# Seven products for eight in the down projection of a two-layer encoder kernel

**Profiler page.** One profiled execution on the slowest core, in us unless ns is written; L12 is line 12 of the kernel. 1 busy time (PEld: TensorE's weight loads), 2 busy tenths in 40 slices (PEclk: granted clock), 3 DMA queues, 4 the chain that ended last, 5 costly groups with the idle time before them and its releaser, 6 DMA issues.

```text
span 1786.0 us, 29514 instructions
## 1 busy us (share of the span) xinstructions
PE 1726.1 (97%) x12913; PEld 1417.9 (79%) x12913; DVE 953.3 (53%) x1260; ACT 766.3 (43%) x1181; POOL 181.0 (10%) x183
## 2 busy tenths in 40 slices
PE   7998899899999999999999999999999999999999
PEld 6877777778888788888887887668887788888887
DVE  5477666446353566425644445975434456634552
ACT  5243554536553444314433235864654434412440
POOL 2001322130100000000000221540010000000000
PEclk9999999999999999999999999999999999999999
DMA  7210000142322232332222222003431233232331
GB/s 249 83 47 1 4 4 27 51 169 101 118 94 61 81 95 95 109 103 72 95 96 94 94 93 71 1 1 118 142 118 48 71 94 95 94 118 71 95 106 60
DMA packets 96444, 149.26 MB, mean 84 GB/s; under 512 B 3479, under 2 KB 50170, under 8 KB 96314
## 3 DMA queue, kind: packets, MB, share of 16 engines
q1 hardware_dynamic: 94727, 142.29, 24.3%
q0 software_dynamic: 1296, 4.95, 0.9%
q10 hardware_dynamic: 291, 0.12, 0.0%
HBM read 145.25 MB, written 2.10 MB: 82 GB/s over the span
## 4 chain that ended last, share of the span: by engine, by line
PE 85%; DVE 6%; ACT 5%; issue 2%; DMA 2%; POOL 1%; POOLq 0%; SPq 0%; DVEq 0%; ACTq 0%
PE PS L372 70%; PE PS L1648 1%; DVE SS L1941 1%; PE PS L1617 1%; PE PS L960 1%; PE PS L686 1%; DVE WLO L338 1%; PE PS L1111 1%; PE PS L1073 1%; ACT WHI L332 1%; DVE AT L1953 1%; PE PS L1772 1%; PE PS L1792 1%; PE PS L1097 1%; DMA WRAW<-ab_w_in 1%
## 5 line engine op out<-in xcount | busy, mean ns | idle before, releaser
L338 DVE TENSOR_TENSOR WLO<-WRAW,WHI 128x2048 fp32r<-128x2048 f32 (+2 forms) x130 | 292.2, 2250 | 434.3 <-ACT WHI L332 434.3
L332 ACT ACTIVATE WHI<-WRAW 128x2048 fp32r<-128x2048 f32 (+1 forms) x131 | 246.5, 1882 | 398.3 <-PE PS L372 368.8
L372 PE MATMUL PS<-HIS,WHI 128*128 128x512 f32 x856 | 334.0, 390 | 3.7 <-DVE LOS L2116 2.1
L372 PE MATMUL PS<-HIS,WLO 128*128 128x512 f32 x856 | 333.1, 389 | 0.0
L372 PE MATMUL PS<-LOS,WHI 128*128 128x512 f32 x856 | 333.0, 389 | 0.0
L372 PE MATMUL PS<-WHI,HIS 128*128 128x512 f32 x608 | 240.5, 396 | 0.1
L372 PE MATMUL PS<-WLO,HIS 128*128 128x512 f32 x608 | 237.2, 390 | 0.0
L372 PE MATMUL PS<-WHI,LOS 128*128 128x512 f32 x608 | 237.0, 390 | 0.0
L372 PEld LDWEIGHTS PS<-HIS,WHI 128*128 128x128 f32 x856 | 160.6, 188 | 38.5 <-issue 5.0
L372 PEld LDWEIGHTS PS<-LOS,WHI 128*128 128x128 f32 x856 | 160.7, 188 | 33.3 <-issue 0.2
L372 PEld LDWEIGHTS PS<-HIS,WLO 128*128 128x128 f32 x856 | 160.7, 188 | 33.3
(11 more groups left out here) (310 smaller groups left out, 2391.0 us busy)
## 6 DMA issues: line engine op xcount, KB each, us to landing
WRAW<-ffn_w_up SPq DMA_DIRECT2D x88, 512.0 KB, 4.7
WRAW<-ffn_w_down SPq DMA_DIRECT2D x20, 1024.0 KB, 5.0
WRAW<-cross_wkv SPq DMA_DIRECT2D x16, 1024.0 KB, 5.0
WRAW<-diff_w_in SPq DMA_DIRECT2D x12, 1024.0 KB, 5.1
WRAW<-ab_w_in SPq DMA_DIRECT2D x10, 1024.0 KB, 6.1
WRAW<-cross_wq SPq DMA_DIRECT2D x8, 1024.0 KB, 5.1
WRAW<-cross_wo SPq DMA_DIRECT2D x8, 1024.0 KB, 5.0
X<-x SPq DMA_DIRECT2D x8, 512.0 KB, 5.2
```

Of the source, the lines that this page charges most:

```text
L332: A.e.activation(part(WHI[place(i)], i), part(WRAW[i % 2], i), ACT.Copy).then_inc(S("w_hi"), 1)
L338: V.e.tensor_tensor(part(WLO[place(i)], i), part(WRAW[i % 2], i), part(WHI[place(i)], i).bitcast(F32), ALU.subtract).then_inc(S("w_lo"), 1)
L372: mm = e.matmul(o, l, r, start=(si == 0 and kk == 0 and q == 0), stop=(si == len(steps) - 1 and kk == nk - 1 and q == 2))
```

**Old kernel.**

| | us |
|---|---|
| median of 3 runs | 1786.89 |
| lowest, highest | 1784.51, 1788.04 |
| the profiled execution | 1787.84 |
| its span | 1786.0 |
| TensorE matmul busy | 1726.1 (97%) |
| VectorE busy | 953.3 (53%) |
| ScalarE busy | 766.3 (43%) |
| GpSimd busy | 181.0 (10%) |

**Task.**

```python
def conv_gated_ffn(h, w_up, conv_w, conv_b, w_down):
    u = h @ w_up                                  # (512, 5632)
    u_pad = jnp.pad(u, ((0, 0), (pad, pad), (0, 0)))
    u = conv_b + sum(u_pad[:, j:j + seq] * conv_w[j] for j in range(CONV_WIDTH))
    gate, val = jnp.split(u, 2, axis=-1)
    return (jax.nn.silu(gate) * val) @ w_down     # (512, 2816) @ (2816, 1024)
...
        x = x + conv_gated_ffn(rms_norm(x, ffn_norm[l]), ffn_w_up[l], ffn_conv_w[l],
                               ffn_conv_b[l], ffn_w_down[l])
```

**Patch.** The 512 x K by K x 1024 down product of each half is cut into 2 x 2 blocks (256 tokens, K/2, 512 columns) and computed as seven block products in place of eight, with sums and differences of the blocks of the activations and of the weights. The products are accumulated in PSUM where the scheme lets them share, and the residual gets seven sums of 256 tokens by 512 columns. GpSimd makes four differences of weight blocks for each pair of row tiles while the up product runs, stores them in DRAM, and they are loaded from there whole, as the other weights are. GpSimd also makes four sums of activation blocks for each group of the up product. ScalarE and VectorE split each operand just ahead of its product. The norm after the first layer is done by other functions, because the residual is finished in another order.

```diff
+    SEVEN = (((0, 0), 0, 4, True, 0, 0), (0, 1, 6, True, 1, 1), (1, 0, 4, False, 0, 1), ((1, 1), 1, 6, False, 0, 1),
+             (2, 0, 4, False, 1, 1), ((1, 0), 1, 2, True, 0, 0), (3, 0, 4, False, 1, 0))
...
+    def seven_pe(T, name, up):
+        e = T.e
+        w, k0, n, i0 = seven[name]
+        for q, (_, part_of, bank, fresh, _, _) in enumerate(SEVEN):
+            if q >= 2:
+                e.wait_ge(*at(name, "slo", q - 1))
+                e.wait_ge(*at(name, "ev", q - 1))
...
+            for p, (a0, a1) in enumerate(((0, 3), (3, n))):
+                i = i0 + 2 * q + p
+                if q < 2:
+                    e.wait_ge(*at(up, "slo", 2 * a1 - 1 + q))
+                e.wait_ge(S("w_lo"), i + 1)
+                for t in range(2):
+                    for m in range(a0, a1):
+                        for r, (wt, ht) in enumerate(((WHI, SHI), (WHI, SLO), (WLO, SHI))):
+                            mm = e.matmul(PS[:, bank + t, :], ht[part_of][:, m, t * P:t * P + P],
+                                          wt[place(i)][:, m - a0, :], start=(fresh and m == 0 and r == 0),
+                                          stop=(m == n - 1 and r == 2), skip_group_check=not fresh)
+                mm.then_inc(sem(name, "done"), 1)
...
+    def seven_act(A, name, up):
+        n, i0 = seven[name][2:]
+        for q in range(7):
+            split_hi(A, i0 + 2 * q + 3)
+            if q == 1:
+                A.e.wait_ge(*at(up, "sdif", 4 * n))
+            if 1 <= q < 6:
+                seven_operand_act(A, name, q)
+            split_hi(A, i0 + 2 * q + 4)
+
+    def seven_dve(V, name):
+        i0 = seven[name][3]
+        for q in range(7):
+            if q >= 1:
+                seven_sum_dve(V, name, q - 1)
+            split_lo(V, i0 + 2 * q + 3)
+            if 1 <= q < 6:
+                seven_operand_dve(V, name, q)
+            split_lo(V, i0 + 2 * q + 4)
+        seven_sum_dve(V, name, 6)
+
+    def seven_sums_pool(G, up, gi):
...
+        e.wait_ge(*at(up, "g", 2 * gi + 2))
+        e.tensor_tensor(x(4), x(2), x(3), ALU.add).then_inc(sem(up, "sdif"), 1)
+        e.tensor_tensor(x(2), x(0), x(2), ALU.subtract).then_inc(sem(up, "sdif"), 1)
+        e.wait_ge(*at(up, "slo", 2 * gi + 2))
+        e.tensor_tensor(x(4), x(4), x(0), ALU.subtract).then_inc(sem(up, "sdif"), 1)
+        e.wait_ge(*at(up, "sdif", 4 * gi + 3))
+        e.tensor_tensor(x(0), x(1), x(4), ALU.subtract).then_inc(sem(up, "sdif"), 1)
...
+    def seven_weights_pool(G, name, m):
+
+        e = G.e
+        r = RW2[m % 2]
+        e.wait_ge(S(f"pool_in{m % 2}"), pair_level[name, m])
+        if diff_level[name, m] > 16:
+            e.wait_ge(S("stored"), diff_level[name, m] - 16)
+        for k, (to, x, y) in enumerate(((0, r[:, 0, 512:], r[:, 0, 0:512]), (2, r[:, 1, 512:], r[:, 0, 512:]),
+                                        (1, r[:, 1, 512:], DW[:, 0, :]), (3, r[:, 1, 0:512], DW[:, 1, :]))):
...
+            e.tensor_tensor(DW[:, to, :], x, y, ALU.subtract).then_inc(sem(name, "wdif"), 1)
+        e.wait_ge(*at(name, "wdif", 4 * m + 4))
+        e.dma_start(diff[name][:, m].rearrange("d q n -> q d n"), DW[:, :, :]).then_inc(S("stored"), 16)
+        if m + 2 < seven[name][2]:
+            load_pair(e, name, m + 2)
...
@@ def up_act
             else:
-                A.e.wait_ge(*at(name, "g", 2 * gi + b - 1))
-                A.e.activation(GHI[2 * gi + b - 2][:, :], SG[b - 2][:, :], ACT.Copy).then_inc(sem(name, "hi"), 1)
+
+                if b == 2:
+                    A.e.wait_ge(*at(name, "g", 2 * gi + 1))
+                else:
+                    A.e.wait_ge(*at(name, "sdif", 4 * gi + 1))
+                A.e.activation(SHI[b - 2][:, gi, :], GX[:, (0, 4)[b - 2], gi, :], ACT.Copy).then_inc(sem(name, "hi"), 1)
...
@@ tensor_program
-                gemm_pe(T, f"dn{l}{h}", ghi, glo, operand=lambda k, l=l, h=h: at(f"up{l}{h}", "lo", k))
+                seven_pe(T, f"dn{l}{h}", f"up{l}{h}")
...
@@ vector_program
-                if (l, h) == (0, 1):
-
-                    side("dn01", residual_and_norm_dve(V, "dn01", "n1", close=True), gemms["dk"][0][0][0][0] + 1)
-                else:
-                    side(f"dn{l}{h}", add_residual(V, f"dn{l}{h}"))
+                seven_dve(V, f"dn{l}{h}")
+            if l == 0:
+                norm_halves_dve(V, "n1")
...
-            for g in range(2):
-                for t in range(NT):
-                    e.wait_ge(*at("dn11", "ev", NT * g + t + 1))
-                    e.dma_start(out[0, t * P:t * P + P, g * 512:g * 512 + 512], X[:, t, g * 512:g * 512 + 512])\
-                        .then_inc(S("stored"), 16)
-            e.wait_ge(S("stored"), 16 * 2 * NT)
+                if i in first_weights:
+                    name = first_weights[i]
+                    e.wait_ge(S("stored"), diff_level[name, seven[name][2] - 1])
+                    for q in range(2):
+                        load_weights(e, name, q)
+
+            for t, c, done in ((0, 1, 4), (1, 1, 5), (0, 0, 6), (1, 0, 7)):
+                e.wait_ge(*at("dn11", "ev", done))
+                for i in range(2 * t, 2 * t + 2):
+                    e.dma_start(out[0, i * P:i * P + P, c * 512:c * 512 + 512], X[:, i, c * 512:c * 512 + 512])\
+                        .then_inc(S("rows_in0"), 16)
+            e.wait_ge(S("rows_in0"), 32 + 16 * 2 * NT)
```

More of the change, by code:

```diff
@@ L194, in build @@
     EX = [sb(f"EX{i}", [P, XH, MEM], R0 + 57344 + 4096 * i) for i in range(2)]
[L196 to L200, removed]
+    FB = 118784
+    GX = sb("GX", [P, 5, 6, 256], FB)
+    SHI = [sb(f"SHI{i}", [P, 6, 256], FB + 30720 + 12288 * i, F32R) for i in range(2)]
+    SLO = [sb(f"SLO{i}", [P, 6, 256], FB + 36864 + 12288 * i, F32R) for i in range(2)]
+    CG = [sb(f"CG{i}", [P, SEQ], FB + 55296 + 2048 * i) for i in range(2)]
+    CV = [sb(f"CV{i}", [P, SEQ], FB + 59392 + 2048 * i) for i in range(2)]
+    SG = [sb(f"SG{i}", [P, SEQ], FB + 63488 + 2048 * i) for i in range(2)]
+    PW = [sb(f"PW{i}", [P, 6, 512], o) for i, o in enumerate((FB + 67584, FB + 79872, 16384, FB + 55296))]
+    PW_PLACE = (0, 1, 2, 3, 0, 1, 3)
+    RW2 = [sb(f"RW2{i}", [P, 2, D], FB + 67584 + 8192 * i) for i in range(2)]
+    DW = sb("DW", [P, 4, 512], FB + 83968)
+    XN1 = sb("XN1", [P, NT, D], FB + 43008)
+    SQH = sb("SQH", [P, 512], FB + 24576)
     TOKK = sb("TOKK", [P, NT, D], R0)
@@ L228, in build @@
     used_at = {}
-    gemms = {}
-    raw_level = []
+    gemms, gemm_order = {}, []
+    raw_level, raw_slot = [], []
+    seven, seven_piece, diff = {}, {}, {}
     slot_total = [0, 0]
@@ L245, in gemm @@
             pieces, nk, i = groups[gi], min(4, k1 - k), len(plan)
-            slot_total[i % 2] += 16 * len(pieces)
-            raw_level.append(slot_total[i % 2])
+            r = raw_slot[-1] ^ 1 if raw_slot else 0
+            slot_total[r] += 16 * len(pieces)
+            raw_slot.append(r)
+            raw_level.append(slot_total[r])
             plan.append((w, k, nk, pieces))
@@ L256, in gemm @@
         gemms[name] = g_list
+        gemm_order.append(name)
         shares(name, "g", done=banks, wused=use.get(name, 0), ev=banks)
@@ L261, in gemm, with seven_gemm @@
                 used_at[i] = at(name, *used_at[i])
+    SEVEN = (((0, 0), 0, 4, True, 0, 0), (0, 1, 6, True, 1, 1), (1, 0, 4, False, 0, 1), ((1, 1), 1, 6, False, 0, 1),
+             (2, 0, 4, False, 1, 1), ((1, 0), 1, 2, True, 0, 0), (3, 0, 4, False, 1, 0))
+    SEVEN_RAW = (0, 4, 4, 0, 2, 1, 3)
+    def seven_gemm(name, w, k0, k1):
+        n = (k1 - k0) // 2
+        seven[name] = (w, k0, n, len(plan))
+        gemm_order.append(name)
+        for q in range(7):
+            for p, (a0, a1) in enumerate(((0, 3), (3, n))):
+                i = len(plan)
+                seven_piece[i] = (name, q, p, a0, a1)
+                raw_slot.append(raw_slot[-1])
+                raw_level.append(None)
+                plan.append(None)
+                used_at[i] = (name, 2 * q + p + 1)
+        shares(name, "g", done=14, ev=7)
+        shares(name, "seven", wdif=4 * n, shi=5, slo=5)
+        diff[name] = nc.dram_tensor(f"diff_{name}", (4, n, P, 512), F32, kind="Internal").ap()
+        for i in range(seven[name][3], len(plan)):
+            used_at[i] = at(name, "done", used_at[i][1])
     halves = [[(0, 512)], [(512, 512)]]
@@ L277, in plan_tail @@
                  [[(c * P, 256), (FF + c * P, 256)] for c in range(c0, c1, 2)], 0, DC, 4)
-            gemm(f"dn{l}{h}", a["ffn_w_down"][l], halves, c0, c1, NT)
+            seven_gemm(f"dn{l}{h}", a["ffn_w_down"][l], c0, c1)
     plan_tail(0)
@@ L323, in load_slab, with load_weights, weights_in @@
         for c0, n in pieces:
-            e.dma_start(WRAW[i % 2][:, 0:nk, off:off + n],
+            e.dma_start(WRAW[raw_slot[i]][:, 0:nk, off:off + n],
                         w[k * P:(k + nk) * P, c0:c0 + n].rearrange("(k p) n -> p k n", p=P))\
-                .then_inc(S(f"raw_in{i % 2}"), 16)
+                .then_inc(S(f"raw_in{raw_slot[i]}"), 16)
```

(203 more changed lines are left out.)

14 lines of the change are left out of this document (7 added, 7 removed).

**Estimate beforehand.** TensorE, without gaps where the change acts, was taken as the bound, so removed matmuls shorten the run: -30.0 + 10.8 (turns) + 2 (norm) + 1.2 (end) = -16.0 us, giving 1771 us, range 1762 to 1784.

**Outcome.** The edit cost 3.9% of the run time.

The changed kernel takes 1854.78 us (median; 1851.31 to 1861.33), the kernel before 1786.34 us beside it: a ratio of 1.0388, with a 95% interval of 1.0357 to 1.0419. It is 68 us slower. The profiled execution took 1855.69 us, its span is 1853.9 us, 67.9 longer than before.

A forecast was written before the change was run, and what follows sets the result against it.

The forecast's parts named there:

- The step that failed: Up product: GpSimd's weight work, some 5 us per pair of row tiles, 5 each for load and store, fits a 21.8 us group.
- The strongest way to the other side: GpSimd at twice its cost or SBUF slowing: TensorE waits in nearly every group, some 22 x 2 us, 1800 us; slower: chance 0.11.
- 132 matmuls removed, 0.2269 us each: Down products: 42 matmuls instead of 48 per pair of row tiles, 462 for 528 per layer, saving 30.0 us in all.
- the four turns from up to down product: TensorE waits for product 1's first weight piece, split behind the last gate: 2.0 us twice, 3.4 us twice, 10.8 in all.
- norm between the layers: Between the layers: last sum twice as wide (1.25 for 0.69 us), all four scalings behind it; 2 us more.
- the end: End of the kernel: the wider last sum and two row tiles stored cost 1.2 us.

**Why the prediction was wrong.**

The prediction was 1771 us, in a range of 1762 to 1784, from 30 us of removed matmuls less 14 us given back. The kernel took 1854.8 us, 68 more than before.

**The main cause.** SyncE loads all weights in one order. The change puts into that order, at the last but one group of each up product, a wait for all of GpSimd's stored weight differences. GpSimd gets through its weight pairs two for each group and stores the last 84.1 us after the first half begins; SyncE stood at the wait from 60.5 us on. For 23.6 us it issued nothing, then two loads of 3 MB together, and only then the next slab of up weights. ScalarE and VectorE had the split of that slab in their order ahead of the evacuation of the group just computed, so TensorE found no free PSUM bank. This happened four times, 72.1 us in all. With nothing changed but the place of that wait and its two loads, one group later, TensorE's waits there fell to 3.0 us and the time to 1783.8 us (0.9972 of the kernel before beside it). With the wait kept and the slab put ahead of the 3 MB, the kernel took 1829.0 us and the waits were 43.0.

The order on ScalarE and VectorE made each wait longer. When TensorE stopped at 684.4 us, the weights of its next 48 matmuls (10.9 us) were split already, and the late slab was split at 698.6. With the evacuation ahead of that split the first wait might have been 3 us in place of 16, and the four by the same reckoning some 22 us in place of 72. This is an estimate from the times of the trace; no run tests it.

**The step that failed** is the sentence that GpSimd's weight work, "some 5 us for a pair of row tiles, with 5 us each for load and store, fits into the 21.8 us of a group". It asked whether GpSimd gets one pair done for each group, and it does: the six pairs took 84.1 us, the time of 3.9 groups. The question that decides is when the last store must have landed for the queue that waits for it, and what stands behind that wait. The order of SyncE's loads was never looked at, and the waits it led to stood in the sum at nothing. The pair was undersized as well: 7.0 us of subtractions where 5 were taken. One subtraction of 128x512 took 1.27 us at best and 3.35 at worst.

**The strongest way to the other side** was named as GpSimd at twice its cost, or both engines slowing each other, with small waits in nearly every group, 1800 us. Its price was added up wrong: 22 waits of 2 us, one for each group, on top of 1771 make 1815. The engine was the right one, but the shape was wrong: no wait in most groups and four of 14 to 22 us, because the lateness reached TensorE through SyncE. The first 88 us of the first up product, with GpSimd busy for 59, ran without a gap.

The terms of the sum, in spans (+67.9 us measured):

| term | predicted | measured | read from |
|---|---|---|---|
| 132 matmuls removed, 0.2269 us each | -30.0 | -30.0 | count of matmuls |
| waits for a late slab, four | 0 | +72.1 | TensorE's waits |
| slower matmuls, behind the four waits and in the last down products | 0 | +12.6 | below |
| the four turns from up to down product | +10.8 | +6.8 | TensorE's waits |
| norm between the layers | +2 | +7.3 | 13.8 against 6.5 us |
| the end | +1.2 | +1.3 | 4.4 against 3.1 us behind the last matmul |
| sum | -16.0 | +70.1 | |

The sum is 2.2 us above the difference of spans; 2.0 of that was gained ahead of the first MLP (it began at 596.6 instead of 598.6 us), where the change does nothing.

- **Slower matmuls.** Behind each wait, in which TensorE had idled for 14 to 22 us, 156 matmuls took 38.0 to 38.1 us, where 0.2269 us each make 35.4: 10.7 us for the four. The granted clock was 1.00 of full in the 88 us ahead of the first wait; behind it the level was 1.2 GHz (0.50) from 700.1 to 705.2 us and 2.4 GHz (1.00) from 705.3 on. Such a wait cost its length and a seventh more. The last 180 matmuls of the program took 42.7 us instead of 40.8, another 1.9. That isn't the work of the long waits: the kernel without GpSimd's weight work had none of them, and its last 180 took 42.6. In both, TensorE had waited 2.4 us at the last turn, and the granted clock was 0.61 in the first 4.4 us behind it in the changed kernel; with the wait in SyncE's order one group later it had waited 2.5 us there, and the 180 took 41.1. What decides between the two stays open. The prediction had no term for the clock.
- **The turns.** The mechanism held: the first product is 30 or 36 matmuls, and the next piece is split only behind the last gate, through GpSimd, ScalarE and VectorE. Its steps took 0.75, 1.48 and 1.77 us. The gate itself came sooner, in the first half about 4.6 us behind the turn instead of 5.65; ScalarE and VectorE split half as many elements of it (0.42 instead of 0.63 us on ScalarE), which fits but was not tested. So there were four waits of 1 to 2.4 us, 6.8 in all, not 10.8.
- **The norm.** Undersized by 5 us. All eight squares of half rows came behind ScalarE's copy of the next weight slab (1.92 us), which TensorE released only at 986.46, with its last down product. Six of them, 0.81 us apart, were on the chain, not the two that depend on the last sum.
- **What would have been right.** With GpSimd's weight work and the wait taken out, other data standing for the differences, the kernel took 1772.6 us, 16.8 less than the kernel before beside it. So the sum of -16.0 us would have been near without the producer's work, in part by luck, since the turns were 4 us too dear in it and the norm 5 us too cheap; the term for the producer was missing. The weight work and its wait cost 11 us more even with the wait in the better place, and there the scheme keeps 5.5 us of its 30.

**What to carry to other kernels.**

A wait put into a queue that feeds several consumers holds all that is behind it: for each new wait there, write down when it is reached, when it is satisfied, and which transfer behind it is needed first. Whether a helper engine fits on average says nothing about that. Large transfers that aren't urgent belong behind small ones that are: in this kernel that order alone was worth 26 us.

**What the runs showed of the hardware.**

VectorE and GpSimd slowed each other only in some instructions. VectorE's difference of 128x256 elements with both inputs in SBUF took 0.42 to 0.50 us without GpSimd's weight work, and up to 1.15 with it; that of 128x2048 had a median of 2.29 us either way and a longest of 2.48 and 3.37. GpSimd's subtractions, 1.27 us at best, reached 3.35. The two that began at 614.83, beside VectorE's steps from PSUM, took 2.55 us together; the two that began at 654.56, while VectorE made two differences of 128x2048 (653.70 to 659.48), took 6.08. VectorE's convolution steps, which read PSUM, stayed between 0.735 and 0.753 us in the changed kernel, with GpSimd busy or not. One group of each engine in the changed kernel (min, median and max in ns, first and last start):

```profile
L644 POOL TENSOR_TENSOR DW<-RW x44: 1277/1366/3347, 602.1 to 1723.6; 128x512 f32<-128x512 f32 x44
```
```profile
L2000 DVE TENSOR_TENSOR SLO<-GX,SHI x44: 424/492/1154, 621.0 to 1803.5; 128x256 fp32r<-128x256 f32 x44
```

The Trainium skill, "SBUF — State Buffer", section "SBUF: two separate sides", says that VectorE, with two SBUF inputs, and GpSimd take one shared port pair in turns, each for a whole instruction. The two distributions agree: the medians stay near the minimum, and the longest are longer by about as much as one instruction of the other engine lasts.
